# First attention: joining a product's two halves with a DMA and GpSimd

**Profiler page.** How to read it: one execution, slowest core, us unless ns; L and a number is a source line. 1 busy time by engine, 2 the same in 40 slices (tenths; PEclk the granted TensorE clock), 3 DMA queues, 4 the chain that set the end, 5 groups by cost and what they waited for, 6 DMA issues and landing times.

```text
span 2586.5 us, 32804 instructions
## 1 busy us (share of the span) xinstructions
PE 2510.2 (97%) x12818; PEld 2103.8 (81%) x12818; DVE 1618.7 (63%) x2541; ACT 1217.1 (47%) x1856; POOL 1135.5 (44%) x759
## 2 busy tenths in 40 slices
PE   5999999999999999999999999999999999999998
PEld 3788898877888888878788888888888888888886
DVE  7564998487555656675833366666776777754343
ACT  4343888344444443332533345544666666642132
POOL 0322544428787773444487334224332223325233
PEclk9999999999999999999999999999999999999999
DMA  6134001322221226553333322212111111157442
GB/s 274 66 108 145 1 1 66 114 79 93 90 82 74 90 102 238 185 175 106 109 109 119 122 74 80 92 66 98 58 50 63 61 58 50 58 208 272 150 183 98
DMA packets 84458, 275.81 MB, mean 107 GB/s; under 512 B 9392, under 2 KB 9520, under 8 KB 84304
## 3 DMA queue, kind: packets, MB, share of 16 engines
q1 hardware_dynamic: 84304, 273.71, 29.9%
HBM read 219.54 MB, written 54.13 MB: 106 GB/s over the span
## 4 chain that ended last, share of the span: by engine, by line
PE 77%; DVE 11%; ACT 5%; DMA 2%; issue 2%; POOL 1%; SPq 1%; DVEq 0%; ACTq 0%; POOLq 0%
PE ps L614 11%; PE ps L616 11%; PE ps L615 11%; PE ps L985 7%; PE ps L987 7%; PE ps L986 7%; PE ps L848 5%; PE ps L825 4%; PE ps L1042 2%; PE ps L806 2%; PE ps L807 2%; DVE wf L3055 2%; PE ps L1044 2%; PE ps L1043 2%; DVE wr L2397 1%
## 5 line engine op out<-in xcount | busy, mean ns | idle before, releaser
L3386 POOL TENSOR_TENSOR hl<-raw,hl 128x1024 fp32r<-128x1024 f32 x161 | 405.4, 2520 | 919.9 <-ACT hl L1401 919.7
L614 PE MATMUL ps<-ht,hl 128*128 128x512 f32 x1552 | 627.7, 404 | 16.6 <-DVE ht L2446 9.5
L616 PE MATMUL ps<-ht,hl 128*128 128x512 f32 x1552 | 608.3, 392 | 0.0
L615 PE MATMUL ps<-ht,hl 128*128 128x512 f32 x1552 | 607.4, 391 | 0.0
L614 PEld LDWEIGHTS ps<-ht,hl 128*128 128x128 f32 x1552 | 293.2, 189 | 78.1 <-DVE ht L2446 9.6
L616 PEld LDWEIGHTS ps<-ht,hl 128*128 128x128 f32 x1552 | 292.6, 189 | 63.8
L615 PEld LDWEIGHTS ps<-ht,hl 128*128 128x128 f32 x1552 | 293.3, 189 | 55.9 <-issue 1.4
L3462 POOL TENSOR_SCALAR wf<-wf,st 128x1024 f32<-128x1024 f32 (+1 forms) x192 | 168.9, 879 | 315.7 <-DVE st L2586 315.6
L1401 ACT ACTIVATE hl<-raw 128x1024 fp32r<-128x1024 f32 x163 | 171.5, 1054 | 176.1 <-PE ps L1044 67.0
L2386 DVE TENSOR_TENSOR ps<-ps,wf 128x512 f32<-128x512 f32 x116 | 80.8, 697 | 152.1 <-PE ps L987 151.9
L2600 DVE TENSOR_TENSOR wr<-ps,wr 128x512 fp32r<-128x512 f32 x192 | 101.0, 554 | 89.8 <-ACT wr L1657 87.3
(11 more groups left out here) (286 smaller groups left out, 5313.0 us busy)
## 6 DMA issues: line engine op xcount, KB each, us to landing
raw<-in_wst SPq DMA_DIRECT2D x243, 512.0 KB, 3.5
wf<-scratch_rows SPq DMA_DIRECT2D x32, 512.0 KB, 5.4
scratch_g<-wf SPq DMA_DIRECT2D x22, 512.0 KB, 2.6
wf<-scratch_g SPq DMA_DIRECT2D x44, 256.0 KB, 4.3
wf<-in_xT SPq DMA_DIRECT2D x16, 512.0 KB, 7.6
htf<-in_wst SPq DMA_DIRECT2D x16, 512.0 KB, 15.4
scratch_ys<-wr SPq DMA_DIRECT2D x16, 512.0 KB, 4.6
ht<-scratch_ys SPq DMA_DIRECT2D x32, 256.0 KB, 5.8
```

The source lines that it names most:

```text
L614: self.op.matmul(out, wh, xh[:, c], start=(j == 0), stop=False)
L615: self.op.matmul(out, wh, xl[:, c], start=False, stop=False)
L616: t = self.op.matmul(out, wl, xh[:, c], start=False, stop=(j == kt - 1))
L3386: self.op.tensor_tensor(K.hl[:, u * 2048 + 1024:u * 2048 + 2048], K.raw[:, i % 3 * 1024:(i % 3 + 1) * 1024], hi.bitcast(F32), ALU.subtract ...
```

**Starting point.**

| what | value |
|---|---|
| median time of three runs | 2590.92 us |
| span of the profiled execution | 2586.5 us |
| TensorE matmul busy, share of the span | 2510.2 us, 97% |
| VectorE, ScalarE, GpSimd busy over the span | 1618.7, 1217.1, 1135.5 us |
| TensorE busy from 262 to 442 us (most of the first attention) | 176.54 of 180 us |
| VectorE, ScalarE, GpSimd busy there | 169.46, 157.04, 84.42 us |
| the DVE additions of halves there (L2609) | 30, of 427 ns, 12.8 us |
| PE idle time put down to waits for GpSimd (L825 on L3462) there | 2.8 us, one wait |
| GpSimd additions of 128x512 f32, all in SBUF (L3475) | 1284 ns each |
| granted TensorE clock there | 1.00 |

**Reference program.**

```python
def block_attention(q, k, v):
    ...
    def one_block(qi):
        s = jnp.einsum('bqkgd,bskd->bkgqs', qi, k, preferred_element_type=jnp.float32) * scale
        p = jax.nn.softmax(s, axis=-1)
        return jnp.einsum('bkgqs,bskd->bqkgd', p.astype(v.dtype), v)
...
        attn = block_attention(q, k, v)
        tok = chunked_token_mlp(z, g_tok_v[l], w_s[l], b_s[l])
        mixed = jnp.concatenate(
            [rmsnorm(attn, g_attn_out[l]), rmsnorm(tok, g_tok_out[l])], axis=-1)
        x = x + gt1 * (mixed @ w_out[l])
```

**Modification.** For the first 31 of the 32 products of the first attention ScalarE copies all 128 rows of the product to an SBUF buffer of 256 columns (four buffers in turn), and this copy frees the PSUM bank. A DMA of the SyncE queue moves the half that lies on the wrong rows to the rows of the head, into a second buffer; GpSimd adds the two into the output. The last product keeps the old form. The SyncE queue's loads of x, which followed the last scores, now follow the last of these DMAs in program order.

```diff
+    def halves(self, n, moved=0):
+
+        o = (8 + moved) * 1024 + (n % 4) * 256
+        return self.htf[:, o:o + 256]
...
         t.then_inc(*self.done("product", A, g // 2))
-        self.emptied[b] = (("out", A, g // 2),)
+        self.emptied[b] = (("halves", g // 2) if A == 1 and g < 63 else ("out", A, g // 2),)
...
# ScalarE, back
+        if A == 1 and g < 63:
+            n = g // 2
+            if n >= 4:
+                self.wait_ge(*K.at("out", 1, n - 4))
+            else:
+                self.wait_ge(*K.at("full", "in", 5, 1))
+            self.op.activation(K.halves(n), K.ps[3][:, o:o + 256],
+                               ACT.Copy).then_inc(*self.done("halves", n))
+            return
...
# VectorE, attend1
-            if s >= 4 and s % 2 == 0:
-                self.back(1, s - 3, (s - 3) // 8, (s - 3) % 8, K.htlf(4 + (s - 3) // 16))
...
# GpSimd
+    def add_halves(self, g):
+
+        K, n = self.K, g // 2
+        hd = g // 8
+        a = slice(64 * (hd % 2), 64 * (hd % 2) + 64)
+        c = slice((n % 4) * 256, (n % 4) * 256 + 256)
+        self.wait_ge(*K.at("halves", n))
+        self.wait_ge(*K.at("moved", n))
+        if hd % 2:
+            self.wait_ge(*self.previous("pool_done"))
+        self.op.tensor_tensor(K.htlf(4 + hd // 2)[a, c], K.halves(n)[a, :], K.halves(n, 1)[a, :],
+                              ALU.add).then_inc(*self.done("out", 1, n))
+        if hd % 2:
+            self.wait_ge(*self.previous("pool_done"))
...
# GpSimd, attend1, after weigh of block s + 2
+            if s >= 4 and s % 2 == 0:
+                self.add_halves(s - 3)
...
# SyncE, attend1
+        for n in range(31):
+            self.wait_ge(*K.at("halves", n))
+            a, o = (slice(0, 64), slice(64, 128))[::-1 if n // 4 % 2 else 1]
+            self.op.dma_start(K.halves(n, 1)[a, :], K.halves(n)[o, :]
+                              ).then_inc(*self.lands("moved%d" % (n % 4), "moved", n))
         self.wait_ge(*K.at("scores", 1, 63))
         for j in range(8):
             self.op.dma_start(K.w(j), d["xT"][j * 128:(j + 1) * 128, :]
```

**Forecast.** The prediction took TensorE to set the pace in the first attention, with VectorE nearly as full. Minus 2.0 us of waits plus 2.1 us at the end gave about 0, so 2591 us, range 2587 to 2596.

**Outcome.** Run time stayed within half a per cent, up by 0.15%.

The kernel with the change takes 2593.53 us (median of 21 runs, 2590.33 to 2598.4), the one before 2590.52 us (21 runs, 2585.82 to 2594.76). The ratio is 1.0015, 95% interval 1.0008 to 1.0021, that is 3.9 us more, between 2.1 and 5.4. The forecast was 2591 us, no change. VectorE's load did fall, and time was lost all the same.

The account below looks back on a forecast made before the run.

Parts of the forecast that it names:

- The verdict: Whole kernel: no change beyond 0.2%, chance 0.81; faster by over 0.2% had 0.07, slower 0.12.
- the sum of zero: Whole kernel: minus 2.0 us from ended waits plus 2.1 us at the attention's end, about 0.
- TensorE sets the pace, and VectorE's 12.8 us are worth little: First attention: TensorE, busy 176.54 of 180 us, paces; taking 30 additions (12.8 us) from VectorE gains only 2 us.
- A gain of 2.0 us from the 2.3 us of waits that fall away: First attention: TensorE's 8 waits for the bank-freeing addition, 2.3 us, end; less what turns up elsewhere, 2 us gained.
- GpSimd never waits for the DMA in the steady state: Steady attention: half lands 2.0 to 2.6 us after issue, GpSimd comes some 4.6 us after the copy, so no wait.
- The end: Attention's end: DMA (2.3 us) and addition (0.65 us) start the squares 2.1 us later, delaying the sums TensorE waits for.
- The loads of x: SyncE queue's loads of x: they start some 9 us later, still ahead of their use.
- The strongest slower way, late DMAs in all 31 pairs (2600 us): First attention: DMAs land after GpSimd comes, scaling 0.3 us late per pair, 2600 us; slower by over 0.2% had 0.12.

Follow-up runs that it names:

- the filling: Kernel with the change, third square at step 52 and product 30 joined the old way, plus 30 unread 64x256 VectorE additions; 2588.78 us, ratio 0.9994 to the kernel before.

**Why the prediction was right in its verdict and wrong in its sum.**

The forecast was 2591 us and no change beyond 0.2%; the change cost 3.9 us (0.15%, interval 0.08 to 0.21%). The verdict and the range hold, the sum of zero doesn't. It was put together from a gain of 2.0 us in the steady part, for TensorE's waits that fall away, and a loss of 2.1 us at the end, where nothing hides the DMA and GpSimd's addition. In the traces the same stretches gave a gain of 0.13 us, a loss of 3.0 us at one place in the middle that the sum did not have, and a loss of 1.3 us at the end, 4.2 us in all. That this still lies within 0.2% (5.2 us) owes something to luck: the upper end of the interval is past it.

**Main cause.** The loss is made where ScalarE, which executes in order, takes up a square of the attention output right after the product that completes it. Joining a product used to take VectorE 0.43 us soon after ScalarE's copy. Now the sum comes from GpSimd, later, and the square holds up everything queued behind it on ScalarE. The first and larger place is the third of the four squares, in step 50 of the attention. There ScalarE waited 3.1 us for GpSimd's addition and TensorE 2.7 us, and the time came out 3.0 us longer. The DMA was not at fault there: it had landed 0.3 us before ScalarE was ready. GpSimd's program has the scaling of a new block ahead of the addition, and that scaling needs the reciprocal of the sum that ScalarE had only just made. With that square taken up two steps later the 3.0 us were gone and the kernel took 2590.75 us, level with the 2590.13 us of the kernel before on the same chip. The second place is the end of the attention. There the DMA's latency is on the path: from the end of ScalarE's copy it took 2.10 us until GpSimd could start the addition, and TensorE's sum of squares came 1.31 us later; with the last but one product joined in the old way it came 1.5 us earlier again. With the late square and the old joining together the kernel took 2589.89 us.

By an estimate from the rows, the addition ahead of the scaling would also have helped at the third square: GpSimd was idle from 405.80 to 407.34 us and the half was there at about 406.0, so the sum would have been ready near 406.9 and ScalarE, free at 406.30, would have waited some 0.6 us in place of 3.1. This order was not run.

**TensorE sets the pace, and VectorE's 12.8 us are worth little: right.** Without the additions VectorE spent 21.2 us waiting for ScalarE (2.5 us before), and in the undisturbed part a block took 2.75 us before and after. Putting 13.8 us of VectorE work back cost 1.05 us, and part of that comes from VectorE and GpSimd slowing each other: GpSimd's scalings took 1.22 in place of 1.13 us where they overlapped the added work.

**A gain of 2.0 us from the 2.3 us of waits that fall away: wrong, it was 0.13 us over 47 of the blocks.** The waits did go. But they were waits of TensorE's weight loads (PEld), which overlap its matmuls, and not of the matmuls. In the kernel before, a product without such a wait and one with it:

```profile
409.17 0.40 PE L807 MATMUL ps<-wr 128*128 128x512 f32 x1
409.17 1.13 PEld L848 LDWEIGHTS ps<-ht,wr 128*128 128x128 f32 x8
409.41 1.10 PE L848 MATMUL ps<-ht,wr 128*128 128x256 f32 x8
...
411.91 0.40 PE L807 MATMUL ps<-wr 128*128 128x512 f32 x1
...
412.13 1.02 PEld L848 LDWEIGHTS ps<-ht,wr 128*128 128x128 f32 x8 [0.26 <-DVE htf L2609]
412.14 1.22 PE L848 MATMUL ps<-ht,wr 128*128 128x256 f32 x8
```

In both the product's matmuls start 0.23 to 0.24 us after the last matmul of the scores; only the eight of them take 1.22 us and not 1.10. So a wait of 0.26 us cost about 0.12 us, and the starts of ScalarE's exponentials say the same: the kernel after gains 0.10 to 0.13 us at three of these waits, 0.36 us in all (blocks 5 to 16). The eight waits were worth about 1 us, by an estimate from these rows. (One gain was of another kind, 0.48 us at block 43: there VectorE also had a copy to do, and with the addition on top it had been late for TensorE.)

And other waits came in their place. GpSimd, now with an addition of 0.73 us in every second block, is late with the scaling in the blocks where it also adds squares, and TensorE's transposes wait for it. The kernel after, GpSimd and TensorE where GpSimd adds one of the squares of the token branch:

```profile
300.45 0.74 POOL L3487 TENSOR_TENSOR htf<-htf 64x256 f32<-64x256 f32 x1 [0.17 <-POOL wf L3474]
...
301.26 1.28 POOL L3504 TENSOR_TENSOR wf<-wf 128x512 f32<-128x512 f32 x1
302.53 1.12 POOL L3474 TENSOR_SCALAR wf<-wf,st 128x1024 f32<-128x1024 f32 x1
...
303.70 0.86 PEld L830 LDWEIGHTS ps<-cst,wf 128*128 128x128 f32 x8 [0.23 <-POOL wf L3474]
```

The three run back to back, the scaling ends at 303.65 and TensorE starts behind it. The gain of 0.36 us over the kernel before was gone by block 24. Between blocks 48 and 49 the same crowding took 0.6 us. A busy sum over the stage (GpSimd waits 93.8 us) does not say that it is idle where the new work comes.

**GpSimd never waits for the DMA in the steady state: right, but the wrong question.** The 64 KB landed 1.9 us after issue (median of 28), an estimate of 2.0 to 2.6 us had been made from the larger transfers, and GpSimd waited for no DMA until the last two products. What was not asked is who reads the sum, and when: one of the three squares inside the attention stood in the very step of its last product. The other two, in steps 36 and 43, read sums that were long done. This is the missing term, 3.0 us.

**The end: mechanism right, size too large for TensorE.** Foreseen were 2.1 us between copy and square and as much for TensorE's sum. Measured were 1.95 us at the square (DMA and its issue 2.10 us, addition 0.74 us, against the 0.92 us of before) and 1.31 us at the sum. The loads of x, which started at 444.8 us in place of 434.4, were in time as foreseen: no engine waited for them. The Trainium skill, page DMA: Bandwidth & Descriptors, section Anatomy of one DMA, gives a DMA a fixed part of about 2.0 us, most of it completion rather than data. The 1.9 us for 64 KB here agree in size, though that section describes another queue's path.

**The strongest slower way, late DMAs in all 31 pairs (2600 us): did not happen.** The loss came from one place in the middle and one at the end.

**What to carry to other kernels.**

When a small operation is moved to a slower path because its new engine has idle time, list the readers of its result and their place in their queues: here nearly all of the loss came from the two of 31 moves whose reader stood directly behind them on an in-order engine. Look also at what the new engine's program has ahead of the operation: at the larger of the two places that order, and not the DMA, made the sum late. Then look at the steps in which the new engine has its own occasional work, since that is where the freed waits come back as new ones. And a full engine is not the pacing engine: taking 12.8 us from one that was busy 169 of 180 us bought about 1 us at most. And a wait of a weight load is not a wait of the matmuls: 0.26 us of the one were about 0.12 us of the other.

**What the runs showed of the hardware.**

VectorE and GpSimd slowed each other when both worked in SBUF at once. With additions of 0.40 us between SBUF tiles put back on VectorE, GpSimd's scalings beside them took 1.22 us and the others 1.13 us. One copy of VectorE shows it too in the kernel before and in the kernel after: GpSimd's scaling beside it took 1.96 and 1.49 us, where the others took 1.13. In the kernel before:

```profile
377.64 1.96 POOL L3462 TENSOR_SCALAR wf<-wf,st 128x1024 f32<-128x1024 f32 x1 [1.26 <-DVE st L2586]
377.92 0.68 DVE L2358 COPY wf<-sm 128x1024 f32<-128x1024 f32 x1
```

TensorE's granted clock fell for a few us in some traces and not in others, at the same place of the same order of TensorE's instructions. Each kernel was traced once, so these are traces of six kernels. In all six traces TensorE stands for 2.5 to 2.8 us ahead of its transposes in the start of the attention, waiting for GpSimd. In four of them (the kernel before among them) the clock stayed at 1.00, and the exponentials of blocks 0 to 5 lie 17.1 us apart; in two, the kernel with the change and the one with the filling, it went to 0.50, the lower of its two levels (1.2 of 2.4 GHz), and they lie 18.7 us apart. The kernel after in that stretch (window, its length, then busy us and instructions by engine, granted clock, DMA share and GB/s):

```profile
267.00:269.00 2.00, 2.00 (x8) 1.71 (x7) 1.68 (x4) 1.79 (x3) 1.12 (x1) 0.50 0.00 0
```

With the last but one product (number 30) alone joined in the old way it fell again behind the 2.69 us stop at step 50:

```profile
413.00:415.00 2.00, 2.00 (x10) 1.81 (x9) 1.89 (x3) 1.03 (x2) 2.00 (x2) 0.50 0.14 33
```

In the kernel with the change a stop of 2.71 us at the same place left the clock at 1.00. Such a fall cost 1.4 to 1.6 us each time. The Trainium skill, page TensorE: Matmul & The Clock Gate, section What's actually happening, says that the gate's watch runs freely of the kernel, so the same kernel shows a different number of slow matmuls at its start from run to run. The traces are in line with that, but no run here shows one kernel both ways. For a comparison of single traces the falls mean that such a stretch has to be taken out before a difference of 2 us is put down to a change. For the change here it means that its new stop of 2.7 us may now and then cost 1.4 us more than the trace of one execution shows; how often was not measured.
